# Three x chunks of each later scan group as 512-column products in two banks, with VectorE's order dealt anew

### What is the reference?

```python
def causal_dwconv(x, w, b):                     # width 4, depthwise
    ...
proj = u @ w_in
q, k, v, z, xbc, dt_raw, qm, gate_logits = jnp.split(proj, split_points, axis=-1)
...
xbc = jax.nn.silu(causal_dwconv(xbc, ssm_conv_w, ssm_conv_b))
xs, bm, cm = jnp.split(xbc, [SSM_INNER, SSM_INNER + SSM_GROUPS * SSM_STATE], axis=-1)
dt = jax.nn.softplus(dt_raw.astype(jnp.float32) + ssm_dt_bias.astype(jnp.float32))
...
# in ssd_chunked_scan, per group g and its 8 heads h (one chunk of 256 tokens):
cb = jnp.einsum('blgn,bsgn->blsg', cc, bc)
y_diag = jnp.einsum('blsg,blsgh,bsghp->blghp', cb, decay, xc)
...
# gated_group_rms_norm(y, z, g)
v = y.astype(jnp.float32) * jax.nn.silu(z.astype(jnp.float32))
v = v * lax.rsqrt(jnp.mean(v * v, axis=-1, keepdims=True) + NORM_EPS)
```

### What was edited?

In the three groups of the loop, the x chunks are made by `gemm_both`, in the banks X_BANKS (0, 1), (3, 4), (0, 1); the banks of z change places. ScalarE copies one half of the two banks to tanh_a, VectorE adds the other half into pad_x (`add_x`), and ScalarE's first tap reads pad_x and not PSUM; its own copy to pad_x goes. VectorE's order in a group of the loop becomes: add_x(0), the decay mask of the group before (`mask_decay`, formerly the last step of that group), convolve(0), split, add_x(1), activate(0), convolve(1), split, add_x(2), scan_out, convolve(2), split, activate(1), activate(2), add_z(0), and on as before. ScalarE runs z's first tanh after the copy of z's second chunk. The first group keeps its form, apart from add_z(0) behind activate(2) and the mask moved out.

```diff
-QM_BANKS, Z_BANKS, XG_BANKS, CB_BANK = (6, 7), ((0, 1), (3, 4)), (2, 5), 7
+QM_BANKS, Z_BANKS, XG_BANKS, CB_BANK = (6, 7), ((3, 4), (0, 1)), (2, 5), 7
+X_BANKS = (0, 1), (3, 4), (0, 1)
...
                 for s in range(2):
                     pe.wait_ge(lo_ready[s], r + 2)
                     pe.wait_ge(bank_free[s], r + 1)
-                    if s == 0:
-                        pe.wait_ge(bank_free[1], r + 1)
+                    pe.wait_ge(bank_free[s + 1], r + 1)
                     gemm_both(pe, s, Z_BANKS[s], tok, between=None if s else between)
...
             with pe.Fori(1, GROUPS) as g:
-                gemm_cols(pe, 2 * g + 1, 0, tok_hi, tok_lo)
-                gemm_cols(pe, 2 * g + 1, 1, tok_hi, tok_lo)
-                gemm_cols(pe, 2 * g + 1, 2, tok_hi, tok_lo)
+                r = 2 * g + 1
+                for s in range(SLOTS):
+                    pe.wait_ge(lo_ready[s], r + 2)
+                    pe.wait_ge(bank_free[s], r + 1)
+                    pe.wait_ge(*((bank_free[1 - s], r + 1) if s < 2 else (bank_free[0], r + 2)))
+                    gemm_both(pe, s, X_BANKS[s], tok)
                 scan(g)
                 rest_of_group(g)
...
+                    if not first:
+                        act.wait_ge(*((z_ready, 2 * g - 1 + s) if s < 2 else (conv_done, 3 * g)))
+                        act.activation(tanh_a[:, s], part_pair(X_BANKS[s], 1), ACT.Copy).then_inc(low_part, 1)
+                        act.wait_ge(bank_free[s], r + 2)
                     for j in range(2):
                         c = conv_tile(s, j, g)
-                        act.activation(conv_a[:, s, j, :], ps[:, s, j * T:(j + 1) * T], ACT.Identity,
-                                       bias=cols_conv[:, TAPS, bass.ds(c, 1)],
-                                       scale=cols_conv[:, TAPS - 1, bass.ds(c, 1)])
-                    act.activation(pad_x[:, s, :, TAPS - 1:], halves(s), ACT.Copy).then_inc(bank_free[s], 1)
+                        src = ps[:, s, j * T:(j + 1) * T] if first else pad_x[:, s, j, TAPS - 1:]
+                        ins = act.activation(conv_a[:, s, j, :], src, ACT.Identity,
+                                             bias=cols_conv[:, TAPS, bass.ds(c, 1)],
+                                             scale=cols_conv[:, TAPS - 1, bass.ds(c, 1)])
+                    if first:
+                        act.activation(pad_x[:, s, :, TAPS - 1:], halves(s), ACT.Copy).then_inc(bank_free[s], 1)
+                    else:
+                        ins.then_inc(conv_begun, 1)
...
                     act.activation(tanh_a[:, s], part_pair(Z_BANKS[s], 1), ACT.Copy).then_inc(low_part, 1)
+                    if s and not first:
+                        z_tanh_of(g, 0)
                     split_hi(act, r + 2, s)
...
                     elif s == 0:
                         exponents(g, 0, range(HPG // 2, HPG))
-                        z_tanh_of(g, 0)
...
+                def add_x(s):
+                    dve.wait_ge(low_part, 6 * g - 2 + s)
+                    dve.tensor_tensor(pad_x[:, s, :, TAPS - 1:], part_pair(X_BANKS[s], 0), tanh_a[:, s],
+                                      ALU.add).then_inc(bank_free[s], 1)
...
+                if not first:
+                    add_x(0)
+                    mask_decay(g)
                 convolve(0)
                 split_lo(dve, r + 1, 0)
                 if first:
                     softplus_rest()
+                else:
+                    add_x(1)
                 activate(0)
                 convolve(1)
                 split_lo(dve, r + 1, 1)
                 if first:
                     activate(1)
-                convolve(2)
+                    convolve(2)
+                else:
+                    add_x(2)
+                    scan_out(g)
+                    convolve(2)
                 split_lo(dve, r + 1, 2)
                 if not first:
-                    scan_out(g)
                     dve.wait_ge(v_ready, g)
-                    add_z(0)
                     activate(1)
-                else:
-                    add_z(0)
                 activate(2)
+                add_z(0)
                 split_lo(dve, r + 2, 0)
                 silu_z(0)
                 add_z(1)
...
                 split_lo(dve, r + 2, 2)
-                dve.wait_ge(cb_masked, g + 1)
-                dve.wait_ge(decay_ready, g + 1)
+            def mask_decay(n):
+
+                dve.wait_ge(cb_masked, n)
+                dve.wait_ge(decay_ready, n)
                 dve.tensor_tensor(decay[:], decay[:], cb[:].unsqueeze(1).to_broadcast([P, HPG, 3 * P]),
                                   ALU.mult).then_inc(decay_cb, 1)
```

More of the change, by code:

```diff
@@ L66 @@
 K_BANKS = (0, 1)
-QM_BANKS, Z_BANKS, XG_BANKS, CB_BANK = (6, 7), ((0, 1), (3, 4)), (2, 5), 7
+QM_BANKS, Z_BANKS, XG_BANKS, CB_BANK = (6, 7), ((3, 4), (0, 1)), (2, 5), 7
+X_BANKS = (0, 1), (3, 4), (0, 1)
 V_BANKS, G1_BANKS, OUT_BANKS, H_BANKS = (2, 5), (0, 7), ((2, 3), (6, 7)), (4, 5, 7, 3)
 F_BANKS = (0, 1), (2, 3)
-WIDE, LOW_KQ = 3, 8 + 3 * GROUPS
+WIDE, LOW_GROUPS = 3, 6 * GROUPS - 3
+LOW_KQ = 8 + LOW_GROUPS
 SUM_BANKS, GATE_BANKS = (0, 1), (6, 7)
@@ L1591, in convolve @@
                 def convolve(s):
-                    dve.wait_ge(bank_free[s], r + 2)
+                    dve.wait_ge(*((bank_free[s], r + 2) if first else (conv_begun, 3 * g - 2 + s)))
                     for tap in range(TAPS - 1):
@@ L1606, in activate @@
                                              ALU.mult).then_inc(conv_done, 1)
+                def add_x(s):
+                    dve.wait_ge(low_part, 6 * g - 2 + s)
+                    dve.tensor_tensor(pad_x[:, s, :, TAPS - 1:], part_pair(X_BANKS[s], 0), tanh_a[:, s],
+                                      ALU.add).then_inc(bank_free[s], 1)
                 def add_z(s):
-                    dve.wait_ge(low_part, 3 * g + s + 1)
+                    dve.wait_ge(low_part, 6 * g + s + 1)
                     dve.tensor_tensor(z_act[:, 2 * s:2 * s + 2, :], part_pair(Z_BANKS[s], 0), tanh_a[:, s],
@@ L1651, in group @@
                     sum_squares(g)
-                dve.wait_ge(low_part, 3 * g + 3)
+                dve.wait_ge(low_part, 6 * g + 3)
                 queries = qm[:, bass.ds(2 * g, 2), :]
@@ L1672, in _ @@
                 group(g)
+            mask_decay(GROUPS)
             def mem_scale(j):
@@ L1696, in heads @@
                 r = RB + i
-                dve.wait_ge(low_part, 3 * GROUPS + 2 * i + 1)
+                dve.wait_ge(low_part, LOW_GROUPS + 2 * i + 1)
                 dve.tensor_tensor(k_t[:], part_pair(K_BANKS, 0), k_t[:], ALU.add).then_inc(bank_free[0], 1)
                 split_lo(dve, r + 1, 0)
-                dve.wait_ge(low_part, 3 * GROUPS + 2 * i + 2)
+                dve.wait_ge(low_part, LOW_GROUPS + 2 * i + 2)
                 dve.scalar_tensor_tensor(q_t[:], part_pair(q_banks(i), 0), DH ** -0.5, q_t[:], ALU.mult,
@@ L1990, in convolve @@
                             else:
-                                dve.wait_ge(conv_begun, 4 * f + 2 * n + j + 1)
+                                dve.wait_ge(conv_begun, 4 * f + (2 * n + j + 1 + SLOTS * (GROUPS - 1)))
                             dve.scalar_tensor_tensor(conv[:, j, :], pad[:, j, tap:tap + T],
```

### What did one profiled run look like?

How to read it: one execution, slowest core, us unless ns; L and a number is a source line. 1 busy time by engine, 2 the same in 40 slices (tenths; PEclk the granted TensorE clock), 3 DMA queues, 4 the chain that set the end, 5 groups by cost and what they waited for, 6 DMA issues and landing times.

```text
span 675.6 us, 10364 instructions
## 1 busy us (share of the span) xinstructions
PE 667.8 (99%) x3926; PEld 585.9 (87%) x3926; DVE 512.1 (76%) x650; ACT 396.4 (59%) x513; POOL 17.0 (3%) x29
## 2 busy tenths in 40 slices
PE   9999999999999999999999999999999999999996
PEld 6999989899888888989888888888899888888885
DVE  5878799989877867976764655556689877777786
ACT  6757888785854646645343433443567566555654
POOL 0000000000010000000000000000130000000001
PEclk9999999999999999999999999999999999999998
DMA  9958586857829644653486655675436555555621
GB/s 324 316 153 284 160 249 205 272 171 236 292 76 259 199 151 135 233 156 110 154 282 226 212 190 184 192 225 177 167 136 192 187 186 186 186 188 188 201 109 62
DMA packets 99615, 131.96 MB, mean 195 GB/s; under 512 B 5759, under 2 KB 74108, under 8 KB 98940
## 3 DMA queue, kind: packets, MB, share of 16 engines
q1 hardware_dynamic: 97720, 126.27, 57.9%
q10 hardware_dynamic: 1860, 5.21, 2.2%
HBM read 130.36 MB, written 2.68 MB: 197 GB/s over the span
## 4 chain that ended last, share of the span: by engine, by line
PE 86%; DVE 6%; DMA 3%; ACT 2%; issue 2%; SPq 1%; DVEq 0%; POOL 0%; POOLq 0%; ACTq 0%
PE ps L397 18%; PE ps L399 18%; PE ps L398 18%; PE ps L390 17%; PE ps L392 9%; DVE conv_a L1598 2%; DVE w_lo L354 2%; DMA w_raw<-w_mem_kv 2%; DMA acs_b<-acs_d 1%; PE ps L756 1%; ACT decay L1200 1%; DVE conv_g L1992 1%; PE ps L452 1%; PE ps L776 1%; PE ps L793 1%
## 5 line engine op out<-in xcount | busy, mean ns | idle before, releaser
L354 DVE TENSOR_TENSOR w_lo<-w_raw,w_hi 128x2048 fp32r<-128x2048 f32 x105 | 240.1, 2287 | 60.9 <-ACT w_hi L350 60.9
L350 ACT ACTIVATE w_hi<-w_raw 128x2048 fp32r<-128x2048 f32 x105 | 200.6, 1911 | 106.4 <-PE ps L399 98.4
L397 PE MATMUL ps<-tok,w_hi 128*128 128x256 f32 x288 | 82.1, 285 | 0.1
L390 PE MATMUL ps<-tok,w_hi 128*128 128x512 f32 x320 | 81.5, 397 | 0.0
L398 PE MATMUL ps<-tok,w_hi 128*128 128x256 f32 x288 | 81.5, 283 | 0.0
L399 PE MATMUL ps<-tok,w_lo 128*128 128x256 f32 x288 | 81.5, 283 | 0.0
L390 PEld LDWEIGHTS ps<-tok,w_hi 128*128 128x128 f32 x320 | 57.6, 189 | 11.2 <-issue 0.7
L390 PE MATMUL ps<-ftok,w_hi 128*128 128x512 f32 x256 | 63.9, 391 | 0.0
L397 PEld LDWEIGHTS ps<-tok,w_hi 128*128 128x128 f32 x288 | 55.3, 192 | 0.4 <-DVE w_lo L354 0.3
L398 PEld LDWEIGHTS ps<-tok,w_hi 128*128 128x128 f32 x288 | 55.3, 192 | 0.1
L399 PEld LDWEIGHTS ps<-tok,w_lo 128*128 128x128 f32 x288 | 55.3, 192 | 0.0
(11 more groups left out here) (311 smaller groups left out, 1257.9 us busy)
## 6 DMA issues: line engine op xcount, KB each, us to landing
w_raw<-w_in SPq DMA_DIRECT2D x96, 512.0 KB, 5.0
w_raw<-w_ffn_up SPq DMA_DIRECT2D x44, 512.0 KB, 4.4
w_raw<-w_ffn_down SPq DMA_DIRECT2D x22, 512.0 KB, 4.2
w_raw<-w_br_ssm SPq DMA_DIRECT2D x16, 512.0 KB, 5.0
w_raw<-w_mem_kv SPq DMA_DIRECT2D x12, 512.0 KB, 4.6
acs_b<-acs_d ACTq DMA_DIRECT2D x4, 1024.0 KB, 5.7
w_raw<-w_br_attn SPq DMA_DIRECT2D x8, 512.0 KB, 4.5
w_raw<-w_br_mem SPq DMA_DIRECT2D x8, 512.0 KB, 4.7
```

Source lines behind the costliest of these rows:

```text
L350: act.activation(w_hi[:, s, :], w_raw[:, s, :], ACT.Copy).then_inc(hi_ready[s], 1)
L354: dve.tensor_tensor(w_lo[:, s, :], w_raw[:, s, :], w_hi[:, s, :].bitcast(F32), ALU.subtract).then_inc(lo_ready[s], 1)
L390: pe.matmul(ps[:, banks[j], :], w_hi[:, s, w], both[:, k], start=k == 0, stop=False)
L397: pe.matmul(o, a[0], b[0], start=start, stop=False, **kw)
```

### What were the times without the change?

| | |
|---|---|
| time, median of 3 runs | 677.37 us (676.22 to 677.61) |
| profiled execution | 677.35 us, span 675.6 us |
| granted TensorE clock, mean | 0.997 |
| PE busy | 667.8 us (99%) |
| PEld busy | 585.9 us (87%) |
| DVE busy | 512.1 us (76%) |
| ACT busy | 396.4 us (59%) |
| chain that ended last | PE 86%, DVE 6%, DMA 3%, ACT 2%, issue 2% |
| 94 to 136 us: PE, DVE, ACT busy | 41.54, 39.98, 31.85 us of 42.00 |

### What was predicted before the run?

It took TensorE to set the pace, with VectorE having little slack. Terms -1.6 + 2.2 + 3.0 gave +3.6 us, taken as +2.6 for overlap: 680.0 us, range 675.7 to 682.5.

### Did it help?

The edit cost 0.98% of the run time.

The kernel after the change takes 683.55 us (median of 4 runs, 683.10 to 684.88) against 677.05 us for the kernel before beside it: 1.0098 times, 95% interval 1.0086 to 1.0111, so 6.5 us slower. The profiled execution took 683.8 us, its span is 682.0 us, and the mean granted clock is 0.996.

The account below looks back on a forecast made before the run.

Parts of the forecast that it names:

- the direction: Whole kernel: slower, by 2.6 us to 680.0 us; chances slower 0.54, same 0.22, faster 0.24.
- That TensorE sets the pace and nine chunks give 1.6 us back on the path: Second and third passes: TensorE's matmuls run without a gap; each x chunk falls from 5.76 to 5.58 us.
- The first transposes 2.2 us later: First loop pass, VectorE ahead of conv_o: adds +1.8, z's add moved -0.6, later start +0.5, wait for conv_a +0.5.
- 0.5 for that wait: First loop pass: convolution's new wait for conv_a, which can begin only once x is summed, +0.5 us.
- not 0.5: First loop pass: VectorE starts 0.5 us later by chunk 0's copy and add, with ScalarE's decay still ahead.
- The query product standing still for 1.0 us in each of three passes: TensorE, query product's second half: waits for cb's late mask, 1.0 us per pass, 3.0 us together, estimated from operation lengths.
- the step from 3.6 down to 2.6 us, for overlap: Whole sum: some standing still should overlap what came before it, so +3.6 us was taken as +2.6 us.

### Why the direction was right and the size was wrong

**The cause.** The change is 6.5 us slower (683.55 against 677.05 us) because the 512-column form puts a round trip between ScalarE and VectorE into every x chunk: ScalarE copies one half of the sum, VectorE adds the other, and only then may ScalarE make the first tap (the first of the convolution's four products) that VectorE's convolution waits for. This made a chain through the two engines longer than TensorE's work. After the change a pass of the loop goes from the add of chunk 0 through VectorE to the end of the third convolution (21.2 us), and from there through ScalarE, without a pause, to the copy of the next chunk 0 and its add (18.3 us): 39.5 us, where TensorE needs 38.1. Three measurements carry this. The form alone, in the old order of VectorE and ScalarE, took 693.72 us (16.7 slower, of which up to 6.9 us, an estimate, are a low clock), the order alone 677.42 us (no difference from 677.06). Starting from the changed kernel with cb's mask moved ahead of z's silu (682.06 us, a pass of 39.44 us), two copies of ScalarE and one add of VectorE moved earlier, with VectorE's and TensorE's operations the same in number and size, took 2.6 us off (679.48 us; the pass 38.5 us, and 38.6 us between transposes before the change). What then remained, 2.1 us between the traces, lies ahead of the first transposes. And in the kernel with cb's mask moved, but not the copies, an operation of ScalarE shortened by 0.64 us shortened the pass by 0.64 us (39.44 to 38.80), though that engine is busy 58% of the span.

**That TensorE sets the pace and nine chunks give 1.6 us back on the path: the step that failed first.** The price of the products was right: three chunks take 16.85 us after and 17.37 before, 0.52 us less. But the same change took the pace away from TensorE. What it saved became waiting time. In the trace after, it reaches the first scan of the loop 0.34 us earlier and nothing of that is left at the transposes of the same pass. The forecast took the lack of gaps in TensorE's work before as a property of the loop and still credited TensorE with its savings after having found that VectorE would be late.

**The first transposes 2.2 us later: right in mechanism, 3.1 us in size.** They moved from 97.01 to 100.08 us. VectorE's stretch ahead of them grew from 22.7 us (74.28 to 96.96) to 24.6 us (75.40 to 100.0): three adds of 0.60 us of pace (start to start) and a wait of 0.88 us for the first tap of chunk 1, less the add of z's first chunk, 0.6; that makes 2.1 us where 1.9 were measured. The forecast had 0.5 for that wait. It also starts 1.1 us later, not 0.5, and of this 0.7 us came from a transfer of the decay sums in the first group that landed later in this trace (issued at 57.16 and not at 56.53 us), with ScalarE's exponents behind it. Over all eight traces those exponents start between 63.5 and 64.5 us, at 63.53 with the form alone and at 64.54 with the copies earlier, so these 0.7 us are taken as scatter and not as an effect of the change.

**The query product standing still for 1.0 us in each of three passes: a wait, not its price.** Its second half needs cb's mask, which came 4.6 us behind conv_o's first start before (95.67 to 100.27 us) and comes 6.3 us behind it after (138.66 to 144.94 us). In the second and third pass the product stood still for 1.2 us each, near the 1.0 forecast, and not in the first, where slow transposes gave VectorE the time. With cb's mask moved earlier the waits were gone, but TensorE then waited 1.4 and 1.2 us at the transposes behind; the pass shortened only from 39.53 to 39.44 us. The whole gain was 1.5 us in the medians. The two traces differ by 2.2 us, and of that 1.24 us lie between the last transposes and the scan behind the loop, where no x chunk of a further pass follows; 0.5 us are the first pass, in which the clock had not fallen, and 0.3 us lie ahead of the loop. Summing waits of an engine that no longer bounds the loop priced the same lateness in the wrong places, and the step from 3.6 down to 2.6 us, for overlap, went the wrong way: nothing of the saving was there to set against the losses. By marks along the loop the loss is 3.1 us at the first transposes, 1.3 more up to the second, 0.8 up to the third and 1.3 up to the scan behind the loop. The last three are 3.3 us, near the 3.0 forecast, but that nearness is luck: only the last of them is the query product's wait, the others are the longer pass.

**The clock: not foreseen, and small in the changed kernel.** After 3.0 us of standing still ahead of the first transposes, the granted clock was 0.50, the 1.2 GHz level, and the eight transposes took 1.76 us in place of 0.93. The way from there to the next scan was 25.6 us, and 24.0 in the kernel with cb's mask earlier, in whose trace the clock stayed at 1.00 after the same pause. Yet the step from add to add was only 0.5 us longer (39.92 against 39.43 us), since VectorE and ScalarE went on with their part meanwhile. Filling the pause with matmuls of zeros moved the median by 0.2 us, inside the spread of the runs (681.87 against 682.06), though without the filling the two runs at the lower mean clock were 0.9 us longer than the other two. With the form alone it was not small: the clock fell in all three passes. The Trainium skill, page "TensorE: Matmul & The Clock Gate", section on the HAM clock gate, says that the window over which the chip judges TensorE's activity runs freely and doesn't restart with the kernel, so that the place of a clock step differs between executions of one kernel. That two traces of nearly the same kernel differ after the same pause agrees with it, but no run here shows that window itself.

**Which engine to look at.** The Trainium skill, page "Perfetto Trace Analysis", section "Identifying the Most-Contended Engine", has the engine with the highest occupancy optimised first, and judges TensorE by its share of peak FLOPs and its weight-load time rather than by matmul time. By busy time VectorE leads here: from 115 to 154 us after the change it was busy 36.14, weight loads 32.96 and ScalarE 28.64 of 39.00 us. Still a ScalarE operation cut by 0.64 us came off the pass in full. The occupancy pointed at one half of the chain; the rows with zero idle time in ScalarE's timeline, and the chain of waits, showed the other.

### What carries over to other kernels?

Before crediting the pacing engine of a software-pipelined loop with a saving, follow the dependence from one operation of the slower partners to the same operation one pass later, across engines, and compare its length with the pacing engine's work: here 39.5 against 38.1 us, with VectorE at 93% and ScalarE at 73% busy. A summation that splits one evacuation into copy, add and use adds a hand-over in each direction; start the copy before ScalarE's next long wait, as the 2.6 us from doing so show. And a wait that vanishes from the pacing engine is no gain until the time from pass to pass has fallen too.

### What did the runs show of the hardware?

A hand-over in both directions costs more than its operations. When VectorE added a chunk and went straight to the convolution, it stood still for 1.42 us for two ScalarE operations that together take 1.09 us; with the activation of 0.60 us of pace between the two it stood still for 0.88 us.

Pauses of TensorE of 4.6, 3.1 and 2.6 us ahead of the transposes (the form alone, its three passes) were each followed by a granted clock of 0.50, and so was one of 3.0 us in the changed kernel. Pauses of 3.0 us at the same place in three other kernels (cb's mask earlier, and with that either ScalarE's copies earlier or its squares shortened) were followed by 1.00, and so was one of 2.6 us ahead of the third x chunk in the trace of the form alone. The length of a pause alone doesn't say whether the clock falls. What decides it stays open, as no kernel here changed only that.
